# The first norm in two feature halves, the first value chunk ahead of the decay's projection, and four unused products

## The edit

The shift is summed in two halves of four columns, the second into the bank that held the scale (so it waits until the scale is read), each with its own addition on VectorE. ScalarE begins the first two pairs of features with the first half, and writes the high part of pair 0 too. The second half of the first weight chunk is made high and low between the pairs. TensorE runs the first value chunk ahead of the decay's projection, feature tile 0 first. VectorE splits chunk 1 ahead of copying the decay's projection, chunks 2 and 3 behind it (before: chunks 1 to 3 behind it). Four products of the identity and x (128x256) that nothing reads come between the scale's row products and its turn into columns.

```diff
--- before.py
+++ after.py
@@ -270,6 +270,9 @@
         scale_in = [sem(f"scale_in{k}") for k in range(KT)]
         first_in = sem("first_in")
         first_hi = sem("first_hi")
+        first_lo = sem("first_lo")
+        shift_mm = sem("shift_mm")
+        shift_done = sem("shift_done")
         ada_more = [sem(f"ada_more{i}") for i in range(ADA_RING)]
         ada_half = sem("ada_half")
         ada_step = sem("ada_step")
@@ -726,19 +729,20 @@
                     if func != ACT.Relu:
                         evacuate(first, 3, multiplied(c0 + 1), func)
 
-            def norm_rows(stage, scale_col, bias_col):
-                for b in range(4):
-                    act.wait_ge(tr_done, 4 * stage + b + 1)
-                    for j in range(2):
-                        kt = 2 * b + j
-                        last = act.activation(h32[:, kt, :], ps[:, 4 + b, j * T:(j + 1) * T], ACT.Identity,
-                                              bias=bias_col(kt) if bias_col else 0.0, scale=scale_col(kt))
-                    if b == 3:
-
-                        ac.inc(last)
-                        act.wait_ge(act_chain, ac.n)
-                        last = act.activation(h_hi[:, 2 * b:2 * b + 2, :], h32[:, 2 * b:2 * b + 2, :], ACT.Copy)
-                    last.then_inc(hh_done, 1)
+            def first_pair(b):
+
+                act.wait_ge(tr_done, b + 1)
+                act.wait_ge(*((mod_done, 2) if b >= 2 else (shift_done, 1)))
+                for j in range(2):
+                    kt = 2 * b + j
+                    last = act.activation(h32[:, kt, :], ps[:, 4 + b, j * T:(j + 1) * T], ACT.Identity,
+                                          bias=mod[:, SH_T * KT + kt:SH_T * KT + kt + 1], scale=gsc[:, kt:kt + 1])
+                if b in (0, 3):
+
+                    ac.inc(last)
+                    act.wait_ge(act_chain, ac.n)
+                    last = act.activation(h_hi[:, 2 * b:2 * b + 2, :], h32[:, 2 * b:2 * b + 2, :], ACT.Copy)
+                last.then_inc(hh_done, 1)
 
             def split_stage(stage, dst, pairs=range(4)):
 
@@ -773,12 +777,13 @@
                 act.activation(srow[0:1, j * 512:(j + 1) * 512], ps[0:1, 2 + j, :], ACT.Copy).then_inc(srow_done, 1)
             act.wait_ge(first_in, 16)
             act.activation(w_hi[:, 0, 0:D], raw[:, 0, 0:D], ACT.Copy).then_inc(first_hi, 1)
+            act.wait_ge(gsc_done, 1)
+            first_pair(0)
+            first_pair(1)
             act.wait_ge(raw_in[0], 16)
             act.activation(w_hi[:, 0, D:2 * D], raw[:, 0, D:2 * D], ACT.Copy).then_inc(hi_done[0], 1)
-
-            act.wait_ge(gsc_done, 1)
-            act.wait_ge(mod_done, 2)
-            norm_rows(TR_N0, lambda kt: gsc[:, kt:kt + 1], lambda kt: mod[:, SH_T * KT + kt:SH_T * KT + kt + 1])
+            first_pair(2)
+            first_pair(3)
             for c in range(1, NSLOT + 1):
                 hi(c)
             act.wait_ge(abs_done, 1)
@@ -1172,15 +1177,14 @@
                 dve.wait_ge(rstd_done, TT * k + t + 1)
                 dve.tensor_scalar(xn[:, t, :], x[:, t, :], rstd[:, t:t + 1], None, ALU.mult).then_inc(nd_done, 1)
 
-            def norm_split(stage):
-
-                for b in range(4):
-                    pair = slice(2 * b, 2 * b + 2)
-                    dve.wait_ge(hh_done, 4 * stage + b + 1)
-                    if b < 3:
-                        link(dve.tensor_copy(h_hi[:, pair, :], h32[:, pair, :]))
-                    dve.tensor_tensor(h_lo[:, pair, :], h32[:, pair, :], h_hi[:, pair, :].bitcast(f32), ALU.subtract)\
-                        .then_inc(hl_done, 1)
+            def split_pair(b):
+
+                pair = slice(2 * b, 2 * b + 2)
+                dve.wait_ge(hh_done, b + 1)
+                if b in (1, 2):
+                    link(dve.tensor_copy(h_hi[:, pair, :], h32[:, pair, :]))
+                dve.tensor_tensor(h_lo[:, pair, :], h32[:, pair, :], h_hi[:, pair, :].bitcast(f32), ALU.subtract)\
+                    .then_inc(hl_done, 1)
 
             def split_tile(stage, t, first, n):
 
@@ -1262,6 +1266,14 @@
                                   cols[:, COL_ADAB + p * KT:COL_ADAB + (p + 1) * KT], ALU.add).then_inc(mod_done, 1)
                 dve.wait_ge(mod_done, n)
 
+            def finish_shift(half):
+
+                dve.wait_ge(*((ada_mm, 2) if half else (shift_mm, 1)))
+                some = slice(4 * half, 4 * half + 4)
+                last = dve.tensor_tensor(mod[:, some], ps[:, half, some], cols[:, COL_ADAB + 4 * half:COL_ADAB + 4 * half + 4],
+                                         ALU.add)
+                last.then_inc(mod_done if half else shift_done, 1)
+
             def lambda_products():
 
                 dve.wait_ge(lam_in, 32)
@@ -1313,19 +1325,25 @@
             finish_early(SC_T, 1, 1)
             dve.scalar_tensor_tensor(gsc[:, 0:KT], mod[:, SC_T * KT:(SC_T + 1) * KT], 1.0,
                                      cols[:, COL_NORM:COL_NORM + KT], ALU.add, ALU.mult).then_inc(gsc_done, 1)
-            finish_early(SH_T, 0, 2)
+            finish_shift(0)
+            finish_shift(1)
             dve.wait_ge(first_hi, 1)
-            dve.tensor_tensor(w_lo[:, 0, 0:D], raw[:, 0, 0:D], w_hi[:, 0, 0:D].bitcast(f32), ALU.subtract)
-            norm_split(TR_N0)
+            dve.tensor_tensor(w_lo[:, 0, 0:D], raw[:, 0, 0:D], w_hi[:, 0, 0:D].bitcast(f32), ALU.subtract)\
+                .then_inc(first_lo, 1)
+            split_pair(0)
+            split_pair(1)
             dve.wait_ge(hi_done[0], 1)
             dve.tensor_tensor(w_lo[:, 0, D:2 * D], raw[:, 0, D:2 * D], w_hi[:, 0, D:2 * D].bitcast(f32), ALU.subtract)\
                 .then_inc(lo_done[0], 1)
+            split_pair(2)
+            split_pair(3)
             dve.wait_ge(rope_done, 1)
 
 
+            lo(1)
             dve.wait_ge(a_mm, 1)
             dve.tensor_copy(g_a[0:GRANK, :], ps[0:GRANK, 4, 0:T]).then_inc(a_done, 1)
-            for c in range(1, NSLOT):
+            for c in range(2, NSLOT):
                 lo(c)
             dve.wait_ge(shp_rest, 16)
             dve.wait_ge(z_mm, 1)
@@ -2106,20 +2124,38 @@
                 last.then_inc(ada_pe, 1)
                 if k == 3:
                     first_norm()
+            pe.wait_ge(nd_done, 2)
+            for n in range(4):
+                pe.matmul(ps[:, 0, 0:T], ident, xn[:, n // 2, 0:T], start=True, stop=True)
             for j in range(KT):
 
                 pe.wait_ge(srow_done, j // 4 + 1)
                 last = pe.matmul(ps[:, 1, j:j + 1], srow[0:1, j * P:(j + 1) * P], shp[0:1, S_ONE:S_ONE + 1],
                                  start=True, stop=True)
             last.then_inc(ada_mm, 1)
-            pe.wait_ge(ada_half, 1)
-            for j in range(KT):
-                if j == 4:
-                    pe.wait_ge(ada_step, 2 * KT)
-                last = pe.matmul(ps[:, 0, j:j + 1], acc[:, j * P:(j + 1) * P], shp[:, S_ONE:S_ONE + 1],
-                                 start=True, stop=True)
-            last.then_inc(ada_mm, 1)
-
+            pe.wait_ge(mod_done, 1)
+            for half, (ready, count) in enumerate(((ada_half, 1), (ada_step, 2 * KT))):
+                pe.wait_ge(ready, count)
+                for j in range(4 * half, 4 * half + 4):
+                    last = pe.matmul(ps[:, half, j:j + 1], acc[:, j * P:(j + 1) * P], shp[:, S_ONE:S_ONE + 1],
+                                     start=True, stop=True)
+                last.then_inc(ada_mm if half else shift_mm, 1)
+
+            pe.wait_ge(mod_done, 2)
+            pe.wait_ge(hl_done, 1)
+            for k in range(2):
+                if k:
+                    chunk_ready(0)
+                else:
+                    pe.wait_ge(first_hi, 1)
+                    pe.wait_ge(first_lo, 1)
+                for t in range(TT):
+                    high, low = h_hi[:, k, t * P:(t + 1) * P], h_lo[:, k, t * P:(t + 1) * P]
+                    for p in range(3):
+                        for n in range(2):
+                            w = (w_hi, w_lo, w_hi)[p][:, 0, k * D + n * 512:k * D + (n + 1) * 512]
+                            last = pe.matmul(ps[:, 2 * t + n, :], (high, high, low)[p], w, start=k == p == 0, stop=False)
+            last.then_inc(used[0], 1)
 
             pe.wait_ge(wal_done, 1)
             wa = lambda w, kt: w[:, kt * GRANK:(kt + 1) * GRANK]
@@ -2131,13 +2167,13 @@
                 pe.matmul(out, wa(g_wah, kt), h_lo[:, kt, :], start=False, stop=False)
                 last = pe.matmul(out, wa(g_wal, kt), h_hi[:, kt, :], start=False, stop=kt == KT - 1)
             last.then_inc(a_mm, 1)
-            h_rows(C_GV, 0, 4, lambda b: (mod_done, 2))
+            h_rows(C_GV + 1, 1, 4)
             pe.wait_ge(a_done, 1)
             for h in range(GH_):
                 last = pe.matmul(ps[:, 6 + h // 2, (h % 2) * T:(h % 2 + 1) * T], g_w2[0:GRANK, h * GDK:(h + 1) * GDK],
                                  g_a[0:GRANK, :], start=True, stop=True)
             last.then_inc(z_mm, 1)
```

(2 more changed lines are left out.)

## What the kernel has to compute

```python
c_act = jax.nn.silu(c)
mod = c_act @ ada_w[i] + ada_b[i]
shift_t, scale_t, gate_t, shift_c, scale_c, gate_c = [
    m[:, None, :] for m in jnp.split(mod, 6, axis=-1)]
h = rmsnorm(x, norm_g[i, 0]) * (1.0 + scale_t) + shift_t
...
q, k, v, r, a_lr = jnp.split(h @ w_in, [hk, 2 * hk, 2 * hk + D_MODEL, 2 * hk + 2 * D_MODEL], axis=-1)
log_a = jax.nn.log_sigmoid((a_lr @ w_a2 + b_a).astype(f32)) / GLA_TAU
...
b = jnp.cumsum(chunks(log_a, dk), axis=2)
q_dec = q * jnp.exp(b)
```

## Where the time went without the edit

| what | value |
| --- | --- |
| time, median of 3 runs | 1361.9 us (1360.17 to 1363.39) |
| profiled execution: time, span | 1358.29 us, 1356.5 us |
| busy TensorE, VectorE, ScalarE (share of the span) | 98%, 74%, 51% |
| chain that ended last: TensorE, VectorE, DMA | 82%, 11%, 3% |
| decay's projection starts, first value chunk ends | 35.26 us, 45.12 us |
| first value chunk on TensorE, 24 products of 128x512 | 5.49 us |
| one product of the decay's projection (128x256), before and after 38.4 us | 0.21 us, 0.12 us |
| the decay's second product on TensorE (L2137) | 45.12 us for 1.93 us |
| decay's chain starts on VectorE (`g_z`, L1333) | 47.15 us |

### Profiler output for the unedited kernel

One profiled execution on the slowest core, in us unless ns is written; L12 is line 12 of the kernel. 1 busy time (PEld: TensorE's weight loads), 2 busy tenths in 40 slices (PEclk: granted clock), 3 DMA queues, 4 the chain that ended last, 5 costly groups with the idle time before them and its releaser, 6 DMA issues.

```text
span 1356.5 us, 17846 instructions
## 1 busy us (share of the span) xinstructions
PE 1322.9 (98%) x7272; PEld 1113.8 (82%) x7272; DVE 1007.2 (74%) x1193; ACT 691.5 (51%) x907; POOL 80.7 (6%) x144
## 2 busy tenths in 40 slices
PE   6999999999999999999999999999999999999997
PEld 2796888888877888888898778888889977888886
DVE  4998788998897887656874444888887445788886
ACT  3733554444647554444534443656555455656653
POOL 0212101110112100000000000000000000000000
PEclk9999999999999999999999999999999999999999
DMA  9896478886680567554465434455554631445540
GB/s 376 354 351 217 156 287 313 315 313 248 249 325 32 202 249 252 213 186 171 158 212 202 156 125 155 156 190 212 188 186 148 226 125 71 147 164 215 208 158 32
DMA packets 46978, 279.62 MB, mean 206 GB/s; under 512 B 5360, under 2 KB 5744, under 8 KB 19888
## 3 DMA queue, kind: packets, MB, share of 16 engines
q1 hardware_dynamic: 33984, 231.57, 47.0%
q0 software_dynamic: 12912, 46.90, 9.3%
HBM read 277.40 MB, written 1.05 MB: 205 GB/s over the span
## 4 chain that ended last, share of the span: by engine, by line
PE 82%; DVE 11%; DMA 3%; ACT 2%; issue 2%; SPq 0%; POOL 0%; DVEq 0%; ACTq 0%
PE ps L1866 29%; PE ps L2047 18%; PE ps L2045 8%; PE ps L1926 7%; PE ps L1965 5%; DVE w_lo L1110 2%; DVE acc L1120 2%; PE ps L2029 2%; PE ps L2030 2%; PE ps L2031 2%; DMA ada<-in_ada_w 2%; DMA early_a<-in_ada_w 1%; PE ps L2050 1%; PE ps L1948 1%; PE ps L2094 1%
## 5 line engine op out<-in xcount | busy, mean ns | idle before, releaser
L1110 DVE TENSOR_TENSOR w_lo<-raw,w_hi 128x2048 fp32r<-128x2048 f32 x209 | 476.0, 2288 | 136.8 <-ACT w_hi L666 136.1
L666 ACT ACTIVATE w_hi<-raw 128x2048 fp32r<-128x2048 f32 x209 | 397.6, 1910 | 146.9 <-PE ps L1866 96.2
L2047 PE MATMUL ps<-h_both,w_hi 128*128 128x512 f32 x1024 | 358.6, 397 | 0.4 <-issue 0.4
L2045 PE MATMUL ps<-h_both,w_lo 128*128 128x256 f32 x896 | 249.9, 279 | 0.0
L2047 PEld LDWEIGHTS ps<-h_both,w_hi 128*128 128x128 f32 x1024 | 186.6, 188 | 37.6 <-issue 1.2
L2045 PEld LDWEIGHTS ps<-h_both,w_lo 128*128 128x128 f32 x896 | 168.9, 189 | 5.8
L1866 PE MATMUL ps<-w_hi,h_both 128*128 128x512 f32 x592 | 169.0, 392 | 0.0
L1866 PEld LDWEIGHTS ps<-w_hi,h_both 128*128 128x128 f32 x592 | 110.3, 188 | 23.9 <-issue 1.4
L1866 PE MATMUL ps<-w_hi,hid_lo 128*128 128x512 f32 x344 | 107.2, 393 | 0.0
L1866 PE MATMUL ps<-w_hi,hid_hi 128*128 128x512 f32 x344 | 107.0, 392 | 0.0
L1866 PE MATMUL ps<-w_lo,hid_hi 128*128 128x512 f32 x344 | 106.6, 391 | 0.0
(11 more groups left out here) (337 smaller groups left out, 1946.4 us busy)
## 6 DMA issues: line engine op xcount, KB each, us to landing
raw<-in_stream SPq DMA_DIRECT2D x209, 1024.0 KB, 4.9
ada<-in_ada_w POOLq DMA_DIRECT2D x80, 512.0 KB, 6.2
ada<-in_ada_w SPq DMA_DIRECT2D x4, 512.0 KB, 5.4
early_hi<-in_ada_w SPq DMA_DIRECT2D x4, 512.0 KB, 12.2
early_lo<-in_ada_w SPq DMA_DIRECT2D x4, 512.0 KB, 12.2
row<-in_gate_b POOLq DMA_DIRECT2D x4, 512.0 KB, 5.3
x<-in_x SPq DMA_DIRECT2D x1, 1024.0 KB, 8.3
early_a<-in_ada_w SPq DMA_DIRECT2D x2, 512.0 KB, 15.9
```

The source lines that it names most:

```text
L666: act.activation(w_hi[:, s, :], raw[:, s, :], ACT.Copy).then_inc(hi_done[s], 1)
L1110: dve.tensor_tensor(w_lo[:, s, :], raw[:, s, :], w_hi[:, s, :].bitcast(f32), ALU.subtract)\
L2045: pe.matmul(ps[:, bank + f, T:2 * T], wl, h_hi[:, kt, :], start=False, stop=False, skip_group_check=True)
L2047: last = pe.matmul(ps[:, bank + f, :], wh, h_both[:, :, kt, :], start=kt == 0, stop=kt == KT - 1)
```

## On the chip

Change in run time: +0.34%.

The changed kernel takes 1364.76 us (median of 15 runs, 1362.07 to 1366.32) against 1359.93 us (15 runs, 1357.89 to 1363.39) of the kernel before: ratio 1.0034, 95% interval 1.0026 to 1.0042, so 3.5 to 5.7 us slower (the interval times 1359.93 us).

A forecast was written before the change was run, and what follows sets the result against it. The prediction took VectorE as the bound from 60 to 80 us, TensorE over the whole span. The decay's chain 1.9 us later, partly taken up by later waits, gave 1.3 us more: 1363.2 us, range 1359.6 to 1365.6 us.

The forecast's parts named there:

- The start of the norm: Before the queries: norm begins about 1 us earlier, first value chunk about 34 us; chunk and projection end near 44.2 us.
- the strongest case for the other side: Clock full by 35 us, projection ends near 42 us, VectorE keeps norm's earlier start: about 1360.5 us; over 0.2% faster 0.12.
- The step that failed: VectorE after the projection's copy: splits chunks 2 and 3, decay's chain begins near 49.1 us instead of 47.15, 1.9 us later.
- The discount: After the wait for g_q: later waits take up a part of the 1.9 us delay, leaving 1.3 us more.

## Afterwards

### Why the direction was right and the size too small

**The number.** The forecast was 1363.2 us, 1.3 us over a time before of 1361.9 us (median of three runs). Measured were 1364.76 us against 1359.93 us, 3.5 to 5.7 us more. The time lies inside the stated range (1359.6 to 1365.6 us) and only 1.6 us above the forecast, but that is partly luck: the time before was taken 2.0 us too high, and this covers part of a rise that came out at 4.6 us where 1.3 us were forecast. A rise of over 0.2%, which came, had been given a chance of 0.18, a time within 0.2% of before 0.70.

**The main cause.** The changed kernel is 3.5 to 5.7 us slower because VectorE begins the decay's chain 4.94 us later (52.09 us instead of 47.15 us), and TensorE then waits 3.9 us instead of 0.3 us for the scaled queries. The changed TensorE program runs the whole second value chunk (24 products; such a chunk took 5.49 us before) between the projection and the decay's small second product, though that product's operand was ready at 45.02 us. With the second value chunk put ahead of the second product in the kernel before, and nothing else changed, the time rose by 3.0 to 6.9 us; with the second product put back ahead of that chunk in the changed kernel, what was left was 1.2 to 3.7 us; with the split of chunk 2 moved ahead of the projection's copy as well, the kernel took 1360.16 us and could not be told from the one before (0.5 us less to 2.3 us more).

**What bounds the kernel there.** The forecast put the bound on VectorE from 60 to 80 us, through the wait for g_q, although TensorE is 98% busy over the span. Right: VectorE's lag of 4.94 us at the chain's start was 4.91 us at both g_q, and the kernel was 5.15 us late when TensorE came to the next transposed norm. TensorE itself began the queries 0.50 us earlier than before (62.94 us against 63.44 us) and lost it all to the waits: the first product behind the keys came at 92.11 us instead of 87.19 us.

**The start of the norm.** The forecast let the four products keep the clock full longer, the shift's loads fall from 3.58 us to 1.8 us, the value chunk begin at about 34 us, and chunk and projection end near 44.2 us. Measured: 2.34 us, since the clock fell in the midst of them (0.81 in 29.0 to 32.7 us), 34.26 us, and the copy began at 44.61 us. Right within 0.6 us, in this one trace; in three other executions with the same start the loads took 1.95, 3.41 and 3.48 us, so the closeness is in part luck. The clock was also back only at about 38 us, as forecast (0.55 in 35.2 to 38.4 us, 1.00 after it); in none of the six traces was it back by 35 us (0.50 to 0.55 in that window), so the strongest case for the other side did not come. All of this bought nothing that the runs can tell: with the halves and the products alone, in the order of before, the kernel took 1357.84 us, ratio 0.9994 (0.9980 to 1.0008).

**The step that failed.** The forecast said that VectorE, after the copy, splits chunks 2 and 3 and begins the chain near 49.1 us, 1.9 us late. The splits did end at 49.42 us, but the chain then waited 2.67 us more. The wait for the decay's second product, and the second value chunk ahead of it on TensorE, stood in no term of the forecast. In the diff the call that runs the first value chunk between projection and second product is replaced by one that runs the second chunk, so a chunk still stands between them, while the projection ends, as forecast, nearly 5 us later. So the delay was 4.94 us and not 1.9 us. With the second product put ahead of that chunk, the forecast's term is the right one: the chain begins right behind the two splits, and the kernel takes 2.4 us more than before (1.2 to 3.7).

**The discount.** The forecast took off 0.6 us (1.9 to 1.3), as later waits would take up a part. In the changed kernel's trace none of the lag was taken up on the way to the queries, nor up to the next norm, and the measured 3.5 to 5.7 us leave little room for it further on. It can happen, though: with the second product put ahead of the second value chunk, and with the halves and the four products alone, VectorE's lag fell from 3.89 to 2.75 us and from 1.86 to 0.51 us between the first scaled queries and the copies of the layer's running state some 40 us later; in that stretch VectorE waits for weights of the modulation in the kernel before and in the changed one (1.4 us each) and hardly in these two (0.3 us or less).

The Trainium skill (PSUM — Partial Sum Buffer, Engine vs sequencer instructions) says that matmuls start and complete in program order. By that rule a ready product waits behind whatever stands ahead of it. The trace agrees: the second product was ready at 45.02 us and began at 49.99 us, as soon as the chunk ahead of it was issued.

### What to carry to other kernels

Follow a small product that feeds a long chain on another engine through the new program order, from its operand's producer to its consumer: TensorE stays busy when a large chunk is put ahead of it, so the cost shows only 30 us later, as a wait of TensorE for the other engine. When an engine's waits in a stretch are few, as VectorE's here, a new wait on it is passed on (4.91 of 4.94 us up to the queries), and the time that TensorE saved ahead of it (chunk and projection done 0.7 us earlier here) buys nothing. When two calls change places, list every third call that stands between them or behind them and ask whose input it makes.

### What the runs showed of the hardware

The clock did not fall at the same point of the program in each execution. With the start of before unchanged, the window from 25.7 to 29.0 us was granted 0.87 in the trace of before and 1.00 in the trace of the kernel with only the second product moved; with the start of the change, 29.0 to 32.7 us was granted 0.81 in the changed kernel, and 0.66, 0.73 and 1.00 in the three others. The shift's loads, the same instructions, took 1.95 to 3.48 us in these four. So one trace can't tell what the four products do to the clock; their effect was not tried apart from the halves. The Trainium skill (TensorE: Matmul & The Clock Gate, Part 1: The HAM clock gate) says something like it of a kernel's first matmuls: how many run at the slow clock varies from run to run. Here it was the fall behind them that varied.

The clock also fell twice further on in the changed kernel, where it stayed at 1.00 in the trace of before. Windows of the changed kernel:

```profile
76.00:80.00 4.00, 1.87 (x12) 1.88 (x13) 4.00 (x6) 0.62 (x1) 0.00 (x0) 0.88 1.03 412
80.00:84.00 4.00, 4.00 (x26) 4.00 (x26) 3.85 (x4) 0.00 (x0) 0.53 (x1) 0.69 1.02 422
...
116.00:120.00 4.00, 4.00 (x12) 2.96 (x11) 3.76 (x5) 0.00 (x0) 1.41 (x4) 0.58 0.94 327
```

The first fall followed the wait of 3.51 us for g_q and added nothing to VectorE's lag: 4.91 us ahead of it, and 4.81 us at the state copies behind it (119.41 us against 114.60 us). The second followed a wait of 1.72 us until 114.77 us, which is not new: in the kernel before the same products waited 1.81 us until 109.95 us, and the clock stayed full. Why it fell in one and not in the other is open. Behind it VectorE's lag had grown to 5.53 us (at g_o, 131.40 us against 125.87 us).

Single traces differ by more than a microsecond in waits for the modulation's weights. VectorE waited 1.3 to 1.4 us for such a load near 102 to 109 us in the traces of before, of the change and of the kernel with only the second product moved, and 0.3 us or less in the three others; and TensorE's wait for the rotated keys, between 345 and 475 us, was 0.9 us in the trace of before and 1.9 us in all five others. The spans of single traces are therefore no measure of the change; why the waits differ was not settled.
